# A gather of 32 tokens by four picks, its weighting on four column quarters, and an eighth ring slot

## The chip, the cores and the metric

The kernel runs on one core of a Trainium2 chip. The metric is the device time of one execution in microseconds. TensorE is called PE (PEld its weight loads), VectorE DVE, ScalarE ACT, GpSimd POOL and SyncE SP, as in the profile.

## The reference

A two-layer trunk over 512 prompt tokens and 8 single-token samples, width 1024, float32. Layer 0 has a gated delta rule and an SSD scan side by side, layer 1 a gated linear attention; each mixer is followed by a feed-forward part that looks up experts per token:

```python
def peer_ffn(h, w_q, keys1, keys2, u_tab, v_tab):
    ...
        q = (tb @ w_q).astype(f32).reshape(blk, PEER_HEADS, 2, half)
        s1 = jnp.einsum('thd,hnd->thn', q[:, :, 0], keys1.astype(f32))
        s2 = jnp.einsum('thd,hnd->thn', q[:, :, 1], keys2.astype(f32))
        ...
        top_s, top_j = lax.top_k(cand, PEER_TOPK)
        expert = jnp.take_along_axis(cand_idx, top_j, axis=-1)
        gate = jax.nn.softmax(top_s, axis=-1)
        pre = jnp.einsum('thkd,td->thk', u_tab[expert], tb).astype(f32)
        act = (jax.nn.gelu(pre) * gate).astype(tb.dtype)
        return jnp.einsum('thk,thkd->td', act, v_tab[expert])
```

With 8 heads and the 16 best experts of each, every token picks 128 experts of 16384, and for each pick a row of u (1024 numbers) and a row of v (1024 numbers) are read: 8 KB. The last norm's output and all final states of the mixers are outputs too.

## The kernel before

**Tiles and gathers.** The prompt is cut into four tiles of 128 tokens, so two layers have eight units (`UNITS`). A unit needs 128 x 128 picks. One gather is an indirect DMA from POOL that fetches 128 rows of the table `uv`, u and v side by side, one row per partition: 128 x 8 KB, 1.05 MB. A gather holds 64 tokens by two picks: partitions 0 to 63 hold one pick of 64 tokens, partitions 64 to 127 another pick of the same tokens. A unit thus has two sub-gather runs, `w` (`SUBS` is 16 in all), of 64 gathers each; 8 gathers for the samples are woven into each layer's last unit. In all there are 1040 gathers, numbered `g`, and every engine walks through them in the same order.

**One gather's way.** POOL waits until the ring slot is free (`v_done`) and issues (L599) into `ring`, which has `RING` = 7 slots. DVE (L2362) multiplies the u half with the tokens' rows in `htok`, which are laid out twice, once for each partition half, and sums to one number per partition. ACT makes the gelu, multiplies with the gate, and writes `diag`, a 128 x 64 weighting: column i holds the weights of token i's two rows. PE multiplies that weighting with the v half (`tile_v`), 512 columns to the lower 64 PSUM partitions and 512 to the upper 64, accumulating over the 64 gathers of the run. A float32 matmul is recorded as two passes. When PE has read the slot, `v_done` rises.

**Borders of runs.** At the end of a run ACT copies the sums out (`copy_out`, 2 gathers into the next run), PE transposes them (`turn`, at `TURN_AT` = 4), and DVE adds them to the residual xT (`add_out`, L2311, at the same 4). For the next run PE spreads 64 token rows over both partition halves (`fold_rows`), twice, and ACT copies each to `htok`.

**What runs beside.** The mixers, projections and choices of experts are generators (`Strand`), whose pieces are tied to gather numbers: after gather g an engine does all pieces whose slot has come. The projections read weight blocks of 512 KB, which SP loads to three slots of `wring`, 8 matmuls each; 4 or 5 matmuls go with one gather (`RATE`). A choice (`topk_step`) makes 139 small steps on DVE, 2 to 6 per gather, and ends in `fold_choice`, which copies the chosen rows and gates from a layout by token to that of the gathers. POOL can't begin a unit before its choice ends (`chosen`).

**Start and end.** Nothing can be gathered before layer 0's mixer is through for the first 256 tokens and the first choice is made, two heads at a time (`first_choice`, with a signal `first_picked` for each two heads). Then PE makes token rows of the first tiles (`first_rows`), ACT and POOL scale the next 256 tokens, and their projection begins beside the gathers. At the end the last run's sums are normed as rows (`last_tile`), the rest by columns in two blocks (`FINAL`), each stored by POOL.

Of the kernel before, what the change touches and what calls it, by code (L numbers as in the profile page):

```python
# [4 lines left out]
P = 128  # L5
# [11 lines left out]
RING = 7  # L17
# [3 lines left out]
STEPS = 139  # L21
# [57 lines left out]
SUBS = 2 * len(UNITS)  # L79
SUB_FIRST = [FIRST[w // 2] + PICKS[w // 2].index((UNITS[w // 2][1], HALF * (w % 2))) for w in range(SUBS)] + [FIRST[-1]]  # L80
# [8 lines left out]
COPY_AT, TURN_AT, FOLD_AT = 2, 4, 6  # L89
# [54 lines left out]
def fold_slot(w):  # L144
    at = SUB_FIRST[w - 1] + FOLD_AT
    if w > 2 and w % 2 == 0:
        v = [v for v in range(len(CHOICES)) if ROW_TILE[v] == w // 2 and CHOICES[v][1] != S][0]
        at = max(at, topk_slot(v, rows_off(v)) + 3)
    return at
# [44 lines left out]
def build_program(nc, io):  # L194
# [5 lines left out]
    with ExitStack() as ctx:  # L200
# [14 lines left out]
        iota = sb("iota", [P, TOPK])  # L215
# [10 lines left out]
        pack = sb("pack", [P, 176])  # L226
# [15 lines left out]
        diag = sb("diag", [P, DIAGS, HALF])  # L242
        folded = sb("folded", [P, HALF])
        h_s = sb("h_s", [P, KD, NS_TOK])
        picked = sb("picked", [P, 2, 2, HALF], u32)
        gates = sb("gates", [P, 2, 2, HALF])
# [157 lines left out]
        row_at, row_at_high = pack[:, 144:160], pack[:, 160:176]  # L404
# [8 lines left out]
        last_y = fin.take(D // 2)  # L413
        ln_row = fin.take(D // 2)
# [45 lines left out]
        def _(sp):  # L460
# [27 lines left out]
            for h in range(2):  # L488
                sp.dma_start(ln_row[HALF * h:HALF * h + HALF], io["ln_row"][:, 512 * h:512 * h + 512].to_broadcast([HALF, 512]))\
                    .then_inc(sem("ln_row_loaded"), 16)  # L490
            for h in range(2):
                sp.wait_ge(sem("h_ready"), LAST_NO + 2 + h)
                sp.dma_start(io["o_yt"][:, 256 * h:256 * h + 256], last_y[:, 256 * h:256 * h + 256]).then_inc(sem("rows_stored"), 16)
# [3 lines left out]
        def _(pool):  # L497
# [75 lines left out]
            def mixers():  # L573
# [3 lines left out]
                for p in range(2):  # L577
# [5 lines left out]
            pool.iota(iota[:, :], pattern=[[1, TOPK]], base=0, channel_multiplier=0,  # L583
                      allow_small_or_imprecise_dtypes=True).then_inc(sem("iota_ready"), 1)
            front = Strand(mixers())
            front.upto(-1)
            for u, (L, unit) in enumerate(UNITS):
                if u:
                    pool.wait_ge(sem("chosen"), 5 * L + unit + 1)
                for j, (t, k) in enumerate(PICKS[u]):  # L590
                    g = FIRST[u] + j
                    if u == 0 and k < HALF and k % TOPK == 0:
                        pool.wait_ge(sem("first_picked"), k // TOPK + 1)
                    if t == S:
                        pool.wait_ge(sem("tail_chosen"), L + 1)
                    index = tail_pick[:, k:k + 1] if t == S else picked[:, HSLOT[t], k // HALF, k % HALF:k % HALF + 1]
# [17 lines left out]
        def _(pe):  # L614
# [452 lines left out]
            def last_rows(g):  # L1067
                if g == ROWS_AT:
                    for h in range(2):
                        for c in range(4):  # L1070
                            last = mm(ps[HALF * h:HALF * h + HALF, 4, c * P:(c + 1) * P],
                                      xT[:, 4 * h + c, TILE_AT[3] + HALF:TILE_AT[3] + P], ident)
                    last.then_inc(sem("last_rows_mm"), 1)

            def turn(w):
                pe.wait_ge(sem("otok_ready"), w + 1)
                for c in range(4):
                    last = pe.transpose(ps[:, w % 2, c * P:(c + 1) * P],
                                        otok[:, 512 * (w % 2) + c * P:512 * (w % 2) + (c + 1) * P], ident)
# [1411 lines left out]
```

## Time and profile before

| | before |
|---|---|
| median of 3 runs | 3376.12 us (3372.03 to 3384.19) |
| the profiled execution's own time | 3373.29 us |
| span of its instructions | 3371.3 us |
| PE busy, share of the span | 2717.7 us, 81% |
| DVE busy | 2109.5 us, 63% |
| ACT busy | 1234.6 us, 37% |
| POOL busy | 1221.1 us, 36% |
| mean granted clock of PE | 0.84 |
| DMA: data, mean rate | 1225.87 MB, 364 GB/s |
| the gathers' issue to landing, median | 11.8 us |

A busy engine need not be the bound: PE's passes overlap and its clock is granted between two levels, 1.2 and 2.4 GHz (0.5 and 1.0 in the rows). The slices of the span matter more than the totals, since stages differ.

### The profile page before, as it was taken

What the parts mean: (1) busy time and instruction counts of PE and PEld (TensorE: products, weight loads), DVE (VectorE), ACT (ScalarE), POOL (GpSimd) and SP (SyncE); (2) the same over time, 40 slices, a digit from 0 to 9 for tenths busy, and PEclk for the clock granted to TensorE, in tenths of its full rate; (3) what the DMA queues carried; (4) which work ended last, traced back from release to release, by engine and by line L of the source; (5) the groups of instructions that cost most, each with busy time, mean ns of one, the idle gap of its engine ahead of it and who ended that gap; (6) DMA issues with size and microseconds to landing.
All of it is one profiled execution on the core that took longest, in us unless ns stands there. A gap on an engine that the chain in (4) does not pass through costs nothing.

```text
span 3371.3 us, 34626 instructions
## 1 busy us (share of the span) xinstructions
PE 2717.7 (81%) x11134; PEld 1372.6 (41%) x11134; DVE 2109.5 (63%) x4889; ACT 1234.6 (37%) x3752; POOL 1221.1 (36%) x1102
## 2 busy tenths in 40 slices
PE   8789996888988689788977789788788666666777
PEld 7767653444544145344523244344344111111133
DVE  4444688675656786565466785576556776754554
ACT  3211365442333343443333343532333343333332
POOL 0100133553433433334244433343333443433342
PEclk9989997997899689889987799797799676767676
DMA  4205698999999999999999999999999999999998
GB/s 158 75 7 192 232 402 328 392 389 377 411 406 398 391 418 383 383 377 383 413 421 421 393 413 400 376 388 422 378 412 384 390 419 421 376 422 422 421 417 333
DMA packets 186153, 1225.87 MB, mean 364 GB/s; under 512 B 21298, under 2 KB 24130, under 8 KB 50803
## 3 DMA queue, kind: packets, MB, share of 16 engines
q0 software_dynamic: 153024, 1115.00, 81.5%
q1 hardware_dynamic: 32946, 108.66, 8.5%
q8 instruction: 88, 1.44, 0.2%
q14 instruction: 95, 0.77, 0.1%
HBM read 1211.73 MB, written 11.84 MB: 363 GB/s over the span
## 4 chain that ended last, share of the span: by engine, by line
PE 47%; DMA 27%; DVE 15%; ACT 5%; issue 3%; DVEq 2%; POOL 1%; SPq 0%; POOLq 0%; ACTq 0%
PE ps L616 47%; DMA ring<-in_uv,picked 21%; DVE ring L2362 6%; DMA ring<-in_uv,tail_pick 4%; DVEq L2152 1%; ACT scratch L1209 1%; POOL ring L599 1%; ACT gated L1209 1%; ACT diag L1209 1%; DVE scratch L2103 1%; ACT L1209 1%; DMA scratch<-in_keys 1%; ACT act_v L1209 1%; DMA wring<-in_weights 0%; DVE scratch L2107 0%
## 5 line engine op out<-in xcount | busy, mean ns | idle before, releaser
L599 POOL DMA_INDIRECT ring<-in_uv,picked x1024 | 1143.5, 1117 | 1808.3 <-PE ps L616 1712.5
L616 PE MATMUL ps<-ring,diag 128*64 128x512 f32 x4096 | 1345.2, 751 | 490.1 <-ACT diag L1209 486.6
L2362 DVE SCALAR_TENSOR_TENSOR ring<-ring,htok 128x1024 f32<-128x1024 f32 x1024 | 1246.6, 1227 | 702.2 <-DMA ring<-in_uv,picked 697.6
L616 PE MATMUL ps<-hT,wring 128*128 128x256 f32 (+1 forms) x3200 | 797.0, 399 | 18.4 <-DVE hT L1603 8.8
L1209 ACT ACTIVATE act_v<-pre 128x1 f32<-128x1 f32 x1040 | 209.9, 202 | 1555.5 <-DVE ring L2362 1554.5
L616 PEld LDWEIGHTS ps<-ring,diag 128*64 128x64 f32 x4096 | 244.1, 156 | 1197.0 <-ACT diag L1209 1016.0
L616 PEld LDWEIGHTS ps<-hT,wring 128*128 128x128 f32 x3200 | 598.8, 194 | 323.2 <-issue 225.5
L1209 ACT ACTIVATE diag<-folded,gated 128x64 f32<-128x64 f32 x1024 | 356.1, 348 | 33.8 <-PE ps L616 0.4
L1209 ACT ACTIVATE gated<-act_v,gates 128x1 f32<-128x1 f32 x1024 | 301.6, 295 | 33.3
L616 PEld LDWEIGHTS ps<-scratch 128*128 128x128 f32 (+2 forms) x1428 | 207.1, 214 | 152.6 <-issue 89.6
L616 PE MATMUL ps<-scratch 128*128 128x128 f32 (+5 forms) x1428 | 244.2, 317 | 30.0 <-DVE scratch L1750 15.6
L1209 ACT ACTIVATE scratch<-ps 128x256 f32<-128x256 f32 (+5 forms) x118 | 64.8, 549 | 204.4 <-PE ps L616 203.9
L1209 ACT ACT_TABLE_LOAD x97 | 124.5, 1283 | 2.4 <-PEq L2468 0.7
L1640 DVE SCALAR_TENSOR_TENSOR keep<-keep,conv_w 128x256 f32<-128x256 f32 x120 | 58.2, 485 | 51.7 <-ACT keep L1209 43.4
L2362 DVE DVE_READ_ACCUMULATOR ring<-ring,htok 128x1 f32 x1024 | 84.5, 83 | 0.0
L525 POOL TENSOR_TENSOR scratch<-scratch,masks 128x512 f32<-128x512 f32 x18 | 25.0, 1398 | 151.0 <-DVE scratch L1727 140.7
L1209 ACT ACTIVATE keep<-ps 128x264 f32<-128x264 f32 (+4 forms) x147 | 43.4, 326 | 84.1 <-PE ps L616 83.9
L2154 DVE MAX8 scratch<-scratch 128x8 f32<-128x128 f32 (+1 forms) x168 | 35.4, 259 | 35.8 <-ACT scratch L1209 34.9
L616 PE MATMUL ps<-gated,ring 128*128 128x1 f32 x256 | 44.8, 305 | 15.6 <-ACT gated L1209 15.6
L616 PEld LDWEIGHTS ps<-gated,ring 128*128 128x128 f32 x256 | 43.4, 264 | 30.4 <-ACT gated L1209 29.6
L1623 DVE TENSOR_TENSOR xT<-ps,xT 128x256 f32<-128x256 f32 (+1 forms) x32 | 13.7, 428 | 59.5 <-PE ps L616 59.5
L1209 ACT ACTIVATE keep<-xT 128x256 f32<-128x256 f32 (+3 forms) x65 | 26.1, 401 | 61.5 <-DVE xT L1623 61.5
(342 smaller groups left out, 1716.5 us busy)
## 6 DMA issues: line engine op xcount, KB each, us to landing
wring<-in_weights SPq DMA_DIRECT2D x200, 512.0 KB, 7.8
ring<-in_uv,picked POOLq DMA_INDIRECT x1024, 11.8
scratch<-in_keys POOLq DMA_DIRECT2D x4, 1024.0 KB, 10.8
scratch<-in_s_gla POOLq DMA_DIRECT2D x4, 1024.0 KB, 12.3
out_o_gla<-scratch POOLq DMA_DIRECT2D x4, 1024.0 KB, 10.4
scratch<-in_s_dn POOLq DMA_DIRECT2D x1, 2048.0 KB, 12.8
scratch<-in_s_ssm POOLq DMA_DIRECT2D x1, 2048.0 KB, 17.1
out_o_dn<-scratch POOLq DMA_DIRECT2D x1, 2048.0 KB, 11.8
```

Of the source, the lines that this page charges most:

```text
L525: pool.tensor_tensor(nl[:, (6 * m + l - 1) % 4, :].rearrange("p (h i) -> p h i", h=4), nmat, mask4(LEVEL0 + l), ALU.mult).then_inc(sem(f"n ...
L599: pool.indirect_dma_start(out=ring[:, g % RING, :], out_offset=None, in_=io["uv"][L], in_offset=bass.IndirectOffsetOnAxis(ap=index, axis=0 ...
L616: return pe.matmul(out, lhsT, rhs, start=start, stop=stop)
L1209: return act.activation(out, in_, func, **k)
L1623: tt(x, ps[:, 2 + b % 2, 0:n], x, ADD).then_inc(sem("gemm_free"), 1)
L1640: last = stt(y, x[:, 3 - s:259 - s], conv_w[:, j, 3 - s:4 - s], y, MUL, ADD)
L2103: tt(e, posf[R, H].rearrange("p h (k a) -> p (h k) a", a=1).to_broadcast(full), each(iota[:, :] if step == 8 else row_at).to_broadcast(ful ...
L2152: dve.drain()
L2154: dve.max(vals[:, 0:8], src)
L2362: stt(x, x, 1.0, h, MUL, MUL, accum_out=pre[:, g % SMALL:g % SMALL + 1]).then_inc(sem("dotted"), 1)
```

## The change

A gather holds 32 tokens by four picks. There are 32 runs of 32 gathers. The weighting is 128 x 32, and four matmuls of 256 columns each go to the four 32-partition quarters of PSUM. Token rows are spread over four partition quarters; three half-row buffers (two in `htok`, one in half of `otok`) take the rows of 64 tokens each. `fold_choice` makes 16 copies where it made 4, in eight steps of a choice (146 steps instead of 139). The residual's add comes two gathers after the turn. The ring has eight slots; the room comes from the scratch for DMA descriptors, 8192 bytes per partition instead of 16384. The counting row `iota` is loaded with `pack` instead of made by POOL. The last run's rows and the norm blocks shrink and grow accordingly (256 and 224 tokens by columns, 32 by rows).

```diff
-RING = 7
+RING = 8
-STEPS = 139
+STEPS = 146
...
+FOLD = 4
+PART = P // FOLD
+NROUND = NPICK // FOLD
+HEAD_ROUNDS = 2 * TOPK // FOLD
+COLS = 1024 // FOLD
+SUBS = FOLD * len(UNITS)
...
-COPY_AT, TURN_AT, FOLD_AT = 2, 4, 6
+COPY_AT, TURN_AT, ADD_AT, FOLD_AT = 2, 4, 6, 8
...
+        half_rows = (htok[:, 0, 0:512], htok[:, 0, 512:1024], otok[:, 512:1024])
+        diag = sb("diag", [P, DIAGS, PART])
...
-        y_out = [fin.take(KD, n) for n in (256, 192, NS_TOK)]
-        FINAL = ((0, 256, 12, 784), (256, 192, 15, SUB_FIRST[15] + TURN_AT + 2))
+        y_out = [fin.take(KD, n) for n in (256, 224, NS_TOK)]
+        FINAL = ((0, 256, 24, 784), (256, 224, 31, SUB_FIRST[31] + ADD_AT + 2))
...
-                    if u == 0 and k < HALF and k % TOPK == 0:
-                        pool.wait_ge(sem("first_picked"), k // TOPK + 1)
+                    if u == 0 and k < NROUND and k % HEAD_ROUNDS == 0:
+                        pool.wait_ge(sem("first_picked"), k // HEAD_ROUNDS + 1)
...
+            def rows_of(bank, at):
+                for c in range(KD):
+                    last = mm(ps[HALF * (c // 4):HALF * (c // 4) + HALF, bank, (c % 4) * P:(c % 4 + 1) * P],
+                              hT[:, c, at:at + HALF], ident)
+                return last
+
             def first_rows():
                 pe.wait_ge(sem("score_ready"), score_no(0))
                 for b in range(2):
                     for c in range(KD):
-                        for s in range(2):
-                            last = mm(ps[HALF * s:HALF * s + HALF, 4 + 2 * b + c // 4, (c % 4) * P:(c % 4 + 1) * P],
-                                      hT[:, c, HALF * b:HALF * b + HALF], ident)
+                        for r in range(FOLD):
+                            last = mm(ps[PART * r:PART * r + PART, 4 + 2 * b + c // 4, (c % 4) * P:(c % 4 + 1) * P],
+                                      hT[:, c, PART * b:PART * b + PART], ident)
                     last.then_inc(sem("fold_mm"), 1)
-                for c in range(KD):
-                    last = pe.transpose(ps[:, c // 4, (c % 4) * P:(c % 4 + 1) * P], hT[:, c, P:2 * P], ident)
+                pe.wait_ge(sem("fold_ready"), 1)
+                for bank, at in ((0, HALF), (1, P), (4, P + HALF)):
+                    last = rows_of(bank, at)
                 last.then_inc(sem("htok_mm"), 1)
...
-            def fold_rows(w, rows):
-                for s in range(2):
-                    last = mm(ps[HALF * s:HALF * s + HALF, w % 2, :], ident[:, HALF * (w % 2):HALF * (w % 2) + HALF], rows)
+            def fold_rows(w, h):
+                pick = ident[:, HALF * h + PART * (w % 2):HALF * h + PART * (w % 2) + PART]
+                for r in range(FOLD):
+                    last = mm(ps[PART * r:PART * r + PART, w % 2, :], pick, half_rows[w // 2 % 3])
                 last.then_inc(sem("fold_mm"), 1)
...
             def tile_v(g, w, k):
                 d, at = TILE_G.index(g) % DIAGS, D
-                for h in range(2):
-                    last = mm(ps[HALF * h:HALF * h + HALF, w % 2, :], diag[:, d, :],
-                              ring[:, g % RING, at + 512 * h:at + 512 * h + 512], k % HALF == 0, k % HALF == HALF - 1)
+                for h in range(FOLD):
+                    last = mm(ps[PART * h:PART * h + PART, w % 2, 0:COLS], diag[:, d, :],
+                              ring[:, g % RING, at + COLS * h:at + COLS * h + COLS], k % NROUND == 0, k % NROUND == NROUND - 1)
                 last.then_inc(sem("v_done"), 1)
...
+            def fold_choice(to, what, slot, g0, g1, subs=range(FOLD)):
+                v = ids[:, what, :].rearrange("p (g s j) -> p g s j", s=FOLD, j=HEAD_ROUNDS)
+                for b in subs:
+                    for r in range(FOLD):
+                        cp(to[PART * r:PART * r + PART, slot, b, g0 * HEAD_ROUNDS:g1 * HEAD_ROUNDS]
+                           .rearrange("p (g j) -> p g j", j=HEAD_ROUNDS), v[PART * b:PART * b + PART, g0:g1, r, :])
...
-                elif i == 138:
-                    if u:
-                        fold_choice(picked, 0, HSLOT[t], 0, PH // 2)
-                    fold_choice(gates, 1, HSLOT[t], 0, PH // 2)
-                    signal("chosen")
+                elif i >= 138:
+                    b = (i - 138) % FOLD
+                    if i >= 138 + FOLD:
+                        fold_choice(gates, 1, HSLOT[t], 0, PH // 2, (b,))
+                    elif u:
+                        fold_choice(picked, 0, HSLOT[t], 0, PH // 2, (b,))
+                    if i == STEPS - 1:
+                        signal("chosen")
...
-                    if g == SUB_FIRST[w] + TURN_AT and w:
+                    if g == SUB_FIRST[w] + ADD_AT and w:
                         add_out(w - 1)
...
-    nc = bacc.Bacc("TRN2", target_bir_lowering=False, num_devices=1)
+    nc = bacc.Bacc("TRN2", target_bir_lowering=False, num_devices=1, dynamic_dma_scratch_size=8192)
```

## Rows read from the trace of the kernel before

**Rows 1.** The page's 40 slices of 84.28 us: GB/s that the DMA engines moved.

```profile
GB/s 158 75 7 192 232 402 328 392 389 377 411 406 398 391 418 383 383 377 383 413 421 421 393 413 400 376 388 422 378 412 384 390 419 421 376 422 422 421 417 333
```

**Rows 2.** The waits: who waited for whom, us in total, times, longest.

```profile
POOL ring L599 <- PE ps L616: 1730.9, 890, 30.7
...
DVE ring L2362 <- DMA ring<-in_uv,picked: 697.6, 570, 12.3
```

**Rows 3.** Stretches: length, busy us per engine, granted clock, DMA share, GB/s.

```profile
628.00:734.00 106.00, 87.10 (x495) 48.09 (x495) 80.92 (x129) 42.53 (x131) 58.48 (x47) 0.95 0.98 390
2154.00:2262.00 108.00, 91.76 (x421) 46.99 (x419) 75.98 (x135) 48.95 (x136) 44.02 (x40) 0.87 0.98 375
2942.00:3142.00 200.00, 135.47 (x348) 24.51 (x348) 99.35 (x163) 69.74 (x246) 76.15 (x81) 0.69 1.01 421
```

**Rows 4.** The gather's line in those stretches: duration ns; issue to landing.

```profile
L599 POOL DMA_INDIRECT ring<-in_uv,picked x41: 932/964/1985, 627.8 to 733.7; - x41
...
DMA to landing us min/median/max: 5.6/8.7/13.8
...
L599 POOL DMA_INDIRECT ring<-in_uv,picked x40: 932/937/1912, 2153.7 to 2259.6; - x40
...
DMA to landing us min/median/max: 5.6/8.3/12.2
...
L599 POOL DMA_INDIRECT ring<-in_uv,picked x81: 936/936/1292, 2942.0 to 3141.6; - x81
...
DMA to landing us min/median/max: 11.5/13.1/14.4
```

**Rows 5.** PE in order of time, a projection and the end: start, us.

```profile
396.22 1.08 PE L616 MATMUL ps<-ring,diag 128*64 128x512 f32 x4
397.23 2.05 PE L616 MATMUL ps<-hT,wring 128*128 128x264 f32 x8
...
3344.65 1.97 PE L616 MATMUL ps<-ring,diag 128*64 128x512 f32 x4 [0.51 <-ACT diag L1209]
```

**Rows 6.** PE and POOL in a long stall; last, the idle time before.

```profile
1512.34 6.45 PE L616 MATMUL ps<-scratch,oneh 128*8 128x256 f32 x16 [3.73 <-ACT scratch L1209]
...
1520.09 2.87 POOL L599 DMA_INDIRECT ring<-in_uv,picked  x1 [9.83 <-PE ps L616]
```

**Rows 7.** PE before the gather phase: whole-array passes, then 64-column passes.

```profile
302.26 7.07 PE L616 MATMUL ps<-hT,wring 128*128 128x256 f32 x32
...
346.02 3.71 PE L616 MATMUL ps<-masks,hT 128*64 128x128 f32 x64 [0.47 <-ACT scratch L1209]
```

**Rows 8.** Stretches as in rows 3: PE's work and granted clock.

```profile
396.00:403.00 7.00, 7.00 (x31) 3.57 (x29) 4.24 (x13) 4.26 (x10) 1.87 (x2) 1.00 0.84 306
1680.00:1764.00 84.00, 65.41 (x258) 26.06 (x256) 49.71 (x129) 30.78 (x101) 33.22 (x35) 0.84 1.01 420
2016.00:2100.00 84.00, 77.55 (x307) 42.15 (x307) 51.21 (x96) 28.33 (x94) 32.64 (x26) 0.98 0.99 400
```

**Rows 9.** DVE, ACT and POOL in order of time at the start.

```profile
317.99 0.71 DVE L2129 CAST picked<-ids 64x16 uint32<-64x16 f32 x4
...
384.48 0.20 ACT L1209 ACTIVATE act_v<-pre 128x1 f32<-128x1 f32 x1
...
387.79 0.97 POOL L599 DMA_INDIRECT ring<-in_uv,picked  x1 [30.73 <-PE ps L616]
```

**Rows 10.** Groups of instructions: busy us, mean ns, idle before, its releasers.

```profile
L599 POOL DMA_INDIRECT ring<-in_uv,picked x1024 | 1143.5, 1117 | 1808.3 <-PE ps L616 1712.5 <-issue 59.7 <-DVEq L1553 35.9
...
L1209 ACT ACTIVATE htok<-ps 128x512 f32<-128x512 f32 x28 | 16.2, 579 | 0.2 <-PE ps L616 0.2
...
L2311 DVE TENSOR_TENSOR xT<-xT,ps 128x512 f32<-128x512 f32 x15 | 10.3, 687 | 59.8 <-PE ps L1078 59.8
```

**Rows 11.** DVE's dots: duration ns min/median/max, first and last start.

```profile
L2362 DVE SCALAR_TENSOR_TENSOR ring<-ring,htok x1024: 1149/1225/2815, 374.6 to 3355.3; 128x1024 f32<-128x1024 f32 x171
```

**Rows 12.** PE's projection weight loads after 385 us: one for each pass.

```profile
L616 PEld LDWEIGHTS ps<-hT,wring 128*128 128x128 f32 x2240 | 412.8, 193 | 276.2 <-issue 219.1 <-DVE hT L1603 1.8
```

More of the change, by code:

```diff
@@ L145, in fold_slot @@
     at = SUB_FIRST[w - 1] + FOLD_AT
-    if w > 2 and w % 2 == 0:
-        v = [v for v in range(len(CHOICES)) if ROW_TILE[v] == w // 2 and CHOICES[v][1] != S][0]
+    if w > 2 and w % FOLD == 0:
+        v = [v for v in range(len(CHOICES)) if ROW_TILE[v] == w // FOLD and CHOICES[v][1] != S][0]
         at = max(at, topk_slot(v, rows_off(v)) + 3)
@@ L1068, in last_rows @@
                 if g == ROWS_AT:
[L1069 to L1072, printed above, removed]
+                    for c in range(2):
+                        for h in range(FOLD):
+                            last = mm(ps[PART * h:PART * h + PART, 4, c * P:(c + 1) * P],
+                                      xT[:, 2 * h + c, TILE_AT[3] + P - PART:TILE_AT[3] + P], ident)
                     last.then_inc(sem("last_rows_mm"), 1)
@@ L1132, in choice @@
                         pe.wait_ge(sem("score_ready"), score_no(u))
-                        for c in range(KD):
-                            last = pe.transpose(ps[:, 4 + c // 4, (c % 4) * P:(c % 4 + 1) * P], hT[:, c, at:at + P], ident)
+                        for h in range(2):
+                            last = rows_of(4 + h, at + HALF * h)
                         last.then_inc(sem("htok_mm"), 1)
@@ L1201, in _ @@
             pe.wait_ge(sem("rows_squared"), 1)
-            for s in range(2):
-                last = mm(ps[HALF * s:HALF * s + HALF, 4, 0:1], folded[:, :], row_sum[:, 0:1])
+            for h in range(FOLD):
+                last = mm(ps[PART * h:PART * h + PART, 4, 0:1], folded[:, :], row_sum[:, 0:1])
             last.then_inc(sem("last_rows_mm"), 1)
@@ L1278, in query_copies @@
                     f(htok[:, 2, :].rearrange("p (b i) -> p b i", b=2), ps[:, 6:8, :], ACT.Copy).then_inc(sem("fold_ready"), 1)
-                    f(htok[:, 0, :].rearrange("p (b i) -> p b i", b=2), ps[:, 0:2, :], ACT.Copy).then_inc(sem("htok_ready"), 1)
+                    for half, bank in ((1, 0), (2, 1), (3, 4)):
+                        last = f(half_rows[half % 3], ps[:, bank, :], ACT.Copy)
+                    last.then_inc(sem("htok_ready"), 1)
                     for group in range(PH // GROUP - 1):
@@ L1482, in choice @@
                         act.wait_ge(sem("htok_mm"), ROW_TILE[u])
-                        act.wait_ge(sem("fold_mm"), 4 * ROW_TILE[u] - 2)
-                        last = f(htok[:, 0, :].rearrange("p (b i) -> p b i", b=2), ps[:, 4:6, :], ACT.Copy)
+                        act.wait_ge(sem("fold_mm"), 2 * (FOLD * ROW_TILE[u] - 3))
+                        for h in range(2):
+                            last = f(half_rows[(2 * ROW_TILE[u] + h) % 3], ps[:, 4 + h, :], ACT.Copy)
                         if t == 2:
@@ L1536, in _ @@
                         act.wait_ge(sem("last_rows_mm"), 1)
-                        f(last_y, ps[:, 4, :], ACT.Copy).then_inc(sem("last_rows"), 1)
+                        f(last_y, ps[:, 4, 0:COLS], ACT.Copy).then_inc(sem("last_rows"), 1)
             front.upto(END - 1)
@@ L1583, in first_norm @@
                 dve.wait_ge(sem("base_loaded"), 32)
-                for r in (slice(0, HALF), slice(HALF, P)):
+                for r in (slice(at, at + PART) for at in range(0, P, PART)):
                     cp(folded[r], ident[r, r])
```

81 lines of the change are left out of this document (34 added, 47 removed).

## The prediction

> **What bounds the kernel now.** I read the page's slices first, then the waits, then the gather's own line stretch by stretch, then PE's and DVE's order of time where the slices sag.
>
> The slices [rows 1] show what the kernel lives from: the gathers' bandwidth. From the sixth slice on, the DMA moves 328 to 422 GB/s. It stands at 417 to 422 wherever hardly anything but gathers runs, and several slices repeat 421 to 422, so I take 421 as full. Over the sixth to the thirty-ninth slice (34 slices of 84.28 us, mean 398) the time that a steady 421 would save is the sum of 84.28 x (1 - x/421) = 154 us; 145 us of it lies in the 20 slices under 410. That is the ceiling for any change that only feeds the DMA better.
>
> Who starves it? The waits [rows 2] say that POOL stood 1730.9 us before the gather's line for the matmul that frees its slot: seven slots, always all taken. How deep the queue is follows from two answers [rows 3, 4]: gathers issued in a stretch, and the median time from issue to landing. Full stretch: 81 gathers in 200 us, one per 2.47 us, each 13.1 us under way, so 13.1/2.47 = 5.3 in flight, 421 GB/s. Poor stretches: 41 in 106 us (2.59), 8.7 us: 3.4 in flight, 390 GB/s; 40 in 108 us (2.70), 8.3 us: 3.1 in flight, 375 GB/s. The missing two slots hold gathers that have landed and wait for DVE, ACT or PE. So the rate depends on how many of seven slots are in flight, and a slot is held by compute until PE's matmul has read it.
>
> PE holds it longest in the projections: one gather's v passes from 396.22 to 397.23, then eight projection passes for 2 us [rows 5], so 3.0 us per gather with PE full. The longest stalls are in-order waits: PE sits in head sums from 1512.34 for 6.45 us, and POOL gets its next slot after 9.83 us of idleness [rows 6].
>
> **The change, part by part.** *The weighting.* One gather's v product is now 2 x 2 passes of 512 columns on two column halves. A whole-array pass of 256 columns takes 7.07/32 = 0.221 us [rows 7], so four lone passes of 512 would take 1.77 us; they take 1.01 from start to start (396.22 to 397.23 [rows 5], granted clock 1.00 [rows 8]): two halves do run together. In the kernel's last stretch one takes 1.97 [rows 5]. After it there are 4 x 2 passes of 256 columns. Four quarters together: 2 x 0.221 = 0.44 us; two at a time: 0.88; one at a time: 1.77. No row has a 32-column weighting, so 0.44 to 1.77 is the bound; nearest is the 64-column row, where all tiles that exist ran together, so I take 0.5 with some issue cost. Issue itself is cheap enough: 64 passes of 128 columns on two halves took 3.71 us, 58 ns each with their weight loads [rows 7], and eight such make 0.46. A projection slot then needs 2.0 + 0.5 = 2.5 us of PE instead of 3.0.
>
> *The eighth slot.* If it is always in flight, 3.4 becomes 4.4 and 3.1 becomes 4.1. Between (3.4, 390) and (5.3, 421) a straight line gives 406 and, from 375, about 400 GB/s; the 20 slow slices, mean 385, at 403 save 20 x 84.28 x (1 - 385/403) = 76 us. If it helps once per burst, it is one gather of 2.47 us in each of those slices, 50 us. If it only waits in SBUF, nothing; with the shorter v, at most the 145. I take 65 for slot and weighting together (0 to 145).
>
> *The folds of the choice.* A copy per 64-partition quadrant pair becomes one per 32 partitions and sub-gather: 76 copies become 304. Four of 16 columns took 0.71 us [rows 9], so one costs 0.18; 228 more make 41 us of DVE. Sixty lie in the start, the rest (24 a choice, 4.3 us) in eight steps just where DVE is already late. DVE waits for DMA 697.6 us in all [rows 2], which covers most of it; uncovered it is 41 us. I take 10 (0 to 41).
>
> The trace has 1117 ns as the mean of a gather's issue on POOL, while POOL idles for 1808.3 us before it [rows 10]: a longer issue is covered. The Trainium skill (SBUF — State Buffer, Who interferes with whom) has copies and casts of VectorE lock GpSimd out of the SBUF port it writes descriptors through. By that rule each of the 228 copies could hold an issue, 41 us more at most, which would make the sum -15.5 in place of -56.5; the trace shows stretched issues (mean 1117 ns against a floor of 932) but room behind each.
>
> *The start.* The first gathers go out after one group's cast; 12 more casts delay them by 2.1 us, all four groups and the gates DVE's first dot by about 11. ACT's first gelu came at 384.48, 10 us after the first dot's start [rows 9, 11], so nearly all of it is covered. The row products grow from 64 passes in 3.71 us to 128 (3.7 to 7.4 us), and three 64-column row sets (48 passes, 2.8 us) replace eight transposes; ACT, POOL's scaling and the first projection blocks wait behind them, and POOL's next gather, 30.73 us idle at 387.79 [rows 9], comes 4 us later. One more gather has landed by then: -2.5. Sum +1.5 (-5 to +8).
>
> *Sub-gather borders* double from 15 to 31. Folding costs ACT 0.58 us twice per border, and DVE waited 59.8 us for 15 turns, 4.0 each [rows 10]. The add moves two gathers (5 us) behind the turn, so I take 0: the wait should vanish; if it stayed at 4.0 for all 31, it were 124 instead of 60, +64 of a DVE that has slack. PE's 16 more pairs of folds (some 0.9 us each) lie in its freed half microsecond per gather.
>
> *Store and end.* The second output block leaves after the last gather instead of 30 gathers before it: its 768 KB, 1.9 us at 421 GB/s, leave the gathers' stream. The last v products take 1.97 us [rows 5]; half of it goes. Together -3 (-5 to 0).
>
> *Half the scratch.* No row shows POOL waiting for descriptor room; a gather's issue is at 0.94 us, its floor, with 5.3 in flight [rows 4]. I take 0, the full ring's own row. If room for the ring lacked, the depth would fall; at 3.1 in flight the whole gather phase would run at 375 instead of 398: +6%, 180 us.
>
> Sum: -65 + 10 + 1.5 + 0 - 3 = -56.5 us. The profiled execution took 3373.29 us by its own time (span 3371.3); the median of the runs is 2.8 above it, 3376.12. So 3316.8 by the one, **3320** by the median.
>
> **Rivals.** *The slot waits in SBUF.* Where DVE or PE is the bound for long, an eighth landed gather changes nothing. For it: the bursts are long [rows 6]. Against: 8.3 us of landing time shows the ring empties first. Gain 10 or so: 3365.
>
> *PE's quarters run one after another.* This ends on the other side. v at 1.77 makes a projection slot 3.8 us against 3.1 that the DMA needs for a gather and half a weight block (1.31 MB at 421 GB/s); 2240 passes from there on [rows 12] are 280 slots: +0.7 each, 196, less 40 for the slot elsewhere: 3530. It decides from 3.1 - 2.0 = 1.05 us per v on. Against it: the two halves.
>
> *The clock falls.* With v halved PE idles more. Busy time by granted clock gives work at full clock: 2016 to 2100, 77.55 x 0.98 = 76 of 84 us; 1680 to 1764, 65% at a clock of 0.84 [rows 8]. A projection stretch, less 26 gathers x 0.5 us, stands at 75%, so near 0.9. Under 2.5/3.1 = 0.8 PE would be the bound: at 0.7, 3.6 us a slot, +140 less 56: 3460.
>
> *DVE turns late.* All copies and all turn waits on the path: 41 + 64 - 65: 3416.
>
> *The DMA is at its limit already.* If the mean of 398 GB/s were all that HBM gives beside the other traffic, the same bytes would take the same 3376. Against it stand whole slices at 421 [rows 1]. The Trainium skill (DMA: Bandwidth & Descriptors, Where 436 GB/s comes from) lets HBM reads of a core bind near 358 GB/s. By that rule no gather could come faster and the time would stay 3376; the trace disagrees by whole slices at 421.
>
> **How the numbers follow.** Forecast 0.70, its own range 3285 to 3350. Slot waits in SBUF 0.13 (half of it a gain over the bound, half none), quarters 0.04, clock 0.05, DVE 0.06, DMA limit 0.02. A measurement tells 0.3%, 10 us, from no change. Faster: 0.70 + 0.06 = 0.76; same 0.06 + 0.02 + a little of the DVE case, 0.10; slower 0.14. The range reaches down to the 76 and more of a slot always in flight (3270) and up past no change to a small loss (3385), leaving some 0.15 above and little below.
>
> **What would show it.** Right: slices under 410 GB/s rise to some 405 and more; landing times in the poor stretches grow from 8 to 11 us at more GB/s; a v product takes 0.5 to 0.6 us start to start at full clock; L2311's wait per add falls from 4.0 us to under 1. Wrong: landing times unchanged (slot held by compute); v above 1 us; a granted clock under 0.8 in the projections; DVE's dots late at the ends of choices and borders; POOL's idle time before the gather no longer ended by PE.

## The result and the profile after

The changed kernel takes 3360.5 us (median of 6 runs, 3359.53 to 3367.96) against 3376.77 before: a ratio of 0.9958, 95% interval 0.9945 to 0.9971. That is 14 us faster (0.42%; 1% is 33.8 us here, and ratios of other runs are turned into microseconds in the same way). The forecast was 56 us. The direction held, but the size is a quarter: the time lies outside the forecast's own range (3285 to 3350) and inside the outer one (3270 to 3385), next to the 3365 of the rival in which the slot waits in SBUF. The profiled execution took 3366.39 us by its own time, span 3364.3.

Line numbers have moved: PE's helper L616 is L619 now, ACT's L1209 is L1220, the gather L599 is L602, the dot L2362 is L2377, the add L2311 is L2326. The page's slices, 84.28 us long before and 84.11 after: PE's granted clock in tenths, first before, then after, and GB/s after, to be read beside [rows 1].

```profile
PEclk9989997997899689889987799797799676767676
...
PEclk9889996886788588768966789767689555555566
...
GB/s 159 75 1 169 258 418 331 368 382 401 412 411 417 390 419 361 394 361 374 419 420 421 399 414 409 401 338 405 382 419 406 388 419 421 383 421 421 421 421 349
```

The mean granted clock over the run is 0.753, where it was 0.84. The mean over the sixth to the thirty-ninth slice is 399 GB/s, where it was 398. Not the whole row rose: some slices did (the tenth from 377 to 401, the thirteenth from 398 to 417, the twenty-sixth from 376 to 401), others fell (the sixteenth from 383 to 361, the eighteenth from 377 to 361, the twenty-seventh from 388 to 338). The waits, beside [rows 2]:

```profile
POOL ring L602 <- PE ps L619: 1662.5, 838, 30.3
...
DVE ring L2377 <- DMA ring<-in_uv,picked: 638.9, 523, 12.2
```

POOL still waits for PE. Whether the gains and the losses have one cause is seen when two stretches are set side by side, gather by gather. First a projection, gathers 720 to 739 by their landing; then the scan of layer 1, gathers 600 to 659 by their issue; last 17 and 24 us inside the latter. Columns as in [rows 3]; before:

```profile
2518.90:2589.10 70.20, 68.27 (x296) 40.69 (x296) 41.32 (x141) 24.25 (x84) 25.01 (x23) 1.00 0.98 372
...
2153.70:2318.40 164.70, 135.43 (x626) 69.05 (x624) 110.96 (x199) 65.03 (x193) 67.88 (x65) 0.85 0.99 390
2194.00:2211.00 17.00, 17.00 (x109) 11.27 (x109) 11.69 (x23) 5.92 (x21) 6.55 (x6) 1.00 0.99 391
```

and after:

```profile
2521.00:2586.20 65.20, 64.37 (x430) 42.77 (x428) 40.75 (x139) 23.30 (x81) 24.34 (x22) 1.00 1.01 402
...
2143.90:2321.30 177.40, 140.41 (x900) 90.47 (x900) 112.91 (x203) 68.57 (x208) 70.32 (x65) 0.66 0.93 365
2187.00:2211.00 24.00, 24.00 (x119) 18.70 (x112) 10.79 (x21) 5.22 (x19) 5.88 (x6) 0.50 0.87 332
```

The projection gains, as was forecast: 5 us less for 20 gathers, 402 GB/s for 372, full clock. (Counted by the issue of the same gathers it is 74.2 and 73.7 us, at 383 and 404 GB/s, so the size hangs on where one cuts.) The scan takes 12.7 us longer for its 60 gathers, and its clock is 0.66 instead of 0.85. PE in order of time at that place, after the change:

```profile
2176.25 1.08 PE L619 MATMUL ps<-ring,diag 128*32 128x256 f32 x8 [2.15 <-ACT diag L1220]
...
2187.64 3.78 PE L619 MATMUL ps<-scratch 32*128 32x256 f32 x8
2191.35 1.08 PE L619 MATMUL ps<-ring,diag 128*32 128x256 f32 x8
2192.36 3.62 PE L619 MATMUL ps<-scratch,state 128*128 128x32 f32 x16
2195.92 1.08 PE L619 MATMUL ps<-ring,diag 128*32 128x256 f32 x8
```

and before:

```profile
2196.40 1.99 PE L616 MATMUL ps<-scratch 32*128 32x256 f32 x8
2198.32 1.08 PE L616 MATMUL ps<-ring,diag 128*64 128x512 f32 x4
2199.33 1.97 PE L616 MATMUL ps<-scratch,state 128*128 128x32 f32 x16
2201.23 1.08 PE L616 MATMUL ps<-ring,diag 128*64 128x512 f32 x4
```

The same scan matmuls take 3.62 to 3.78 us where they took 1.97 to 1.99, and the halved v product takes 1.08 again. PE is full for 24 us, at half clock: a gather costs 4.6 us of PE there, 2.9 before. Its last idle time before that, 2.15 us, ended at 2176.25; the clock was 1.00 from 2180 to 2185 and 0.50 from 2187 on, so here it fell while PE was busy.

The second loss is on DVE: the copies of a choice, before and after (busy us, mean ns).

```profile
L2129 DVE CAST picked<-ids 64x64 uint32<-64x64 f32 (+1 forms) x44 | 8.3, 188 | 1.3
...
L2129 DVE COPY gates<-ids 64x64 f32<-64x64 f32 x32 | 6.2, 195 | 0.5
```

```profile
L2143 DVE CAST picked<-ids 32x32 uint32<-32x32 f32 (+1 forms) x176 | 35.5, 202 | 4.5
...
L2143 DVE COPY gates<-ids 32x32 f32<-32x32 f32 x128 | 23.4, 183 | 4.0 <-issue 0.2
```

That is 58.9 us for 14.5: 44.4 more, about as sized (41). At the end of the fourth choice DVE and then PE show what follows from them:

```profile
1278.79 1.71 DVE L2143 CAST picked<-ids 32x32 uint32<-32x32 f32 x8
1280.57 1.53 DVE L2143 COPY gates<-ids 32x32 f32<-32x32 f32 x8
1282.12 1.23 DVE L2377 SCALAR_TENSOR_TENSOR ring<-ring,htok 128x1024 f32<-128x1024 f32 x1
...
1283.44 1.71 DVE L2143 COPY gates<-ids 32x32 f32<-32x32 f32 x8
...
1286.88 1.76 DVE L2258 MEMSET scratch<- 128x2048 f32 x1 [0.38 <-issue]
```

```profile
1281.75 1.99 PE L619 MATMUL ps<-hT,wring 128*128 128x256 f32 x8
1289.13 2.05 PE L619 MATMUL ps<-scratch 128*128 128x128 f32 x8 [5.39 <-ACT scratch L1220]
1291.11 1.08 PE L619 MATMUL ps<-ring,diag 128*32 128x256 f32 x8
1292.12 3.50 PE L619 MATMUL ps<-hT,wring 128*128 128x256 f32 x8
```

Up to 3.3 us of copies go with one dot, so landed gathers wait; the sample choice's first step (the MEMSET) stands behind the copies, ACT's next step behind the MEMSET, and PE, in order, idles 5.39 us for ACT, with v products queued behind. It then runs at half clock: a projection block takes 3.50 us.

### The profile page after: what moved, and what is told of

Its sections match the earlier page's. It is cut to its first block, busy times and chain, and to the rows that moved or that the text cites. A ratio compares the mean times of both kernels' runs of the same rounds, so it can differ in the third digit from the quotient of the medians.

```text
span 3364.3 us, 44515 instructions
## 1 busy us (share of the span) xinstructions
PE 2389.2 (71%) x15852; PEld 1424.6 (42%) x15852; DVE 2153.0 (64%) x5135; ACT 1221.9 (36%) x3808; POOL 1240.6 (37%) x1101
## 4 chain that ended last, share of the span: by engine, by line
PE 35%; DMA 32%; DVE 20%; ACT 6%; issue 3%; DVEq 3%; POOL 1%; SPq 0%; ACTq 0%; POOLq 0%
PE ps L619 35%; DMA ring<-in_uv,picked 28%; DVE ring L2377 8%; DVEq L2166 2%; ACT scratch L1220 1%; ACT L1220 1%; POOL ring L602 1%; ACT gated L1220 1%; ACT diag L1220 1%; DMA scratch<-in_keys 1%; DMA out_o_gla<-scratch 1%; DVE scratch L2117 1%; ACT act_v L1220 1%; DVE keep L1654 1%; ACT keep L1220 1%
## 5 line engine op out<-in xcount | busy, mean ns | idle before, releaser
L602 POOL DMA_INDIRECT ring<-in_uv,picked x1024 | 1167.9, 1141 | 1730.5 <-PE ps L619 1599.9
L2377 DVE SCALAR_TENSOR_TENSOR ring<-ring,htok 128x1024 f32<-128x1024 f32 x1024 | 1247.7, 1230 | 644.1 <-DMA ring<-in_uv,picked 638.9
L619 PE MATMUL ps<-ring,diag 128*32 128x256 f32 x8192 | 861.9, 508 | 760.9 <-ACT diag L1220 744.7
L619 PE MATMUL ps<-hT,wring 128*128 128x256 f32 (+1 forms) x3200 | 810.7, 404 | 19.4 <-DVE hT L1617 8.7
L1220 ACT ACTIVATE act_v<-pre 128x1 f32<-128x1 f32 x1040 | 209.8, 202 | 1590.2 <-DVE ring L2377 1589.2
L619 PEld LDWEIGHTS ps<-ring,diag 128*32 128x32 f32 x8192 | 195.8, 125 | 1271.8 <-ACT diag L1220 1095.9
L619 PEld LDWEIGHTS ps<-hT,wring 128*128 128x128 f32 x3200 | 607.1, 197 | 233.4 <-issue 129.5
L1220 ACT ACTIVATE diag<-folded,gated 128x32 f32<-128x32 f32 x1024 | 329.0, 321 | 34.2 <-PE ps L619 0.7
L1220 ACT ACTIVATE gated<-act_v,gates 128x1 f32<-128x1 f32 x1024 | 301.6, 295 | 33.2
L619 PE MATMUL ps<-scratch 128*128 128x128 f32 (+5 forms) x1428 | 273.6, 343 | 51.1 <-ACT scratch L1220 29.7
L619 PEld LDWEIGHTS ps<-scratch 128*128 128x128 f32 (+2 forms) x1428 | 233.0, 240 | 133.1 <-issue 67.1
L1220 ACT ACTIVATE scratch<-ps 128x256 f32<-128x256 f32 (+5 forms) x118 | 64.6, 547 | 187.2 <-PE ps L619 186.3
L2377 DVE DVE_READ_ACCUMULATOR ring<-ring,htok 128x1 f32 x1024 | 83.4, 81 | 0.0
L619 PE MATMUL ps<-gated,ring 128*128 128x1 f32 x256 | 49.6, 323 | 24.6 <-ACT gated L1220 24.6
L1220 ACT ACTIVATE keep<-ps 128x264 f32<-128x264 f32 (+4 forms) x147 | 42.9, 322 | 59.9 <-PE ps L619 59.9
L619 PEld LDWEIGHTS ps<-gated,ring 128*128 128x128 f32 x256 | 48.2, 289 | 33.1 <-ACT gated L1220 33.1
L619 PE MATMUL ps<-htok,masks 128*32 128x512 f32 x320 | 60.8, 844 | 0.0
L619 PE MATMUL ps<-keep,masks 8*128 8x256 f32 (+7 forms) x128 | 38.4, 439 | 29.7 <-DVE keep L1584 27.3
```

The costliest lines, as they stand in the source:

```text
L602: pool.indirect_dma_start(out=ring[:, g % RING, :], out_offset=None, in_=io["uv"][L], in_offset=bass.IndirectOffsetOnAxis(ap=index, axis=0 ...
L619: return pe.matmul(out, lhsT, rhs, start=start, stop=stop)
L1220: return act.activation(out, in_, func, **k)
L2377: stt(x, x, 1.0, h, MUL, MUL, accum_out=pre[:, g % SMALL:g % SMALL + 1]).then_inc(sem("dotted"), 1)
```

## The experiments

Three theories went in. **A**: the short product lets PE idle, its clock falls, and other PE work gives the gain back. **B**: the eighth slot mostly holds gathers that have landed. **C**: the copies make DVE late. Each kernel is compared with the kernel before on the same chip, so it is the ratios that are set side by side, not the medians.

**The slot alone.** Ring and scratch alone did not build and gave no time; the counting row goes along because it frees a semaphore.

```
-RING = 7
+RING = 8
...
-        row_at, row_at_high = pack[:, 144:160], pack[:, 160:176]
+        row_at, row_at_high, iota = pack[:, 144:160], pack[:, 160:176], pack[:, 176:192]
...
-    nc = bacc.Bacc("TRN2", target_bir_lowering=False, num_devices=1)
+    nc = bacc.Bacc("TRN2", target_bir_lowering=False, num_devices=1, dynamic_dma_scratch_size=8192)
```

> The kernel before with the ring at 8 slots, the scratch at 8192 bytes and the counting row loaded with its table (which frees a semaphore for the slot); the v product, the folds and the copies are those of before. With seven slots the short product came out 17 us over the kernel before, with eight 17 us under it, so the slot is worth some 33 us beside the short product. Theory A (the short product and its 228 copies cost time, the slot gives it): 3340 to 3350 us, clock 0.82 or more, faster than the whole change. Theory B (the slot pays only together with a product that frees slots sooner): 3360 to 3375 us.

Measured: 3357.6 us, 0.9937 (0.9921 to 0.9953), 21 us faster, clock 0.84. That is between the theories. By the ratios it is more than the whole change gives, so the other parts together cost 7 us; the two intervals overlap a little, so that cost is hardly told from nothing.

**Seven slots in the changed kernel** (`RING = 7`, all else as changed).

> The changed kernel with seven ring slots, all else as changed (the short v product, the copies, half the scratch). Theory A: the short product costs about as much by the clock as it gives, 3375 to 3390 us, clock 0.75. Theory B: the slot gave nothing, so 3362 us, as the changed kernel. Theory C: 3375 to 3385 us, with DVE's dots late at the ends of choices.

Measured: 3395.62 us, 1.0059 (1.0036 to 1.0081), 20 us slower than before and above the ranges of all three theories. With the short product the slot is worth 34 us, with the long one 21: the parts do not simply add up. Short product, copies and borders without the slot are a loss. B, taken as "the slot gives nothing", falls.

**PE filled at every gather.**

```
+            def keep_busy(w):
+                for h in range(FOLD):
+                    mm(ps[PART * h:PART * h + PART, w % 2, COLS:2 * COLS], ident[:, 0:PART],
+                       masks[:, 0:2, :].rearrange("p a c -> p (a c)"), False, False)
...
+                        if k % NROUND:
+                            keep_busy(w)
                         pe.wait_ge(sem("weighed"), TILE_G.index(g) + 1)
                         tile_v(g, w, k)
```

> The changed kernel in which PE makes eight more passes of 256 columns ahead of its wait for a gather's weighting, into a part of the bank that nobody reads; the output is that of the reference. PE does as much work per gather as before the change, but the ring slot is freed by the short product. Theory A: the mean granted clock comes back to 0.83 or more, the stretch at 2187 to 2211 us no longer runs at 0.50, and the time falls to 3335 to 3350 us. Theory B: the time stays at 3360 or rises with PE's work, up to 3375 us. Theory C: 3360 to 3370 us.

Measured: 3363.32 us, 0.9959 (0.9944 to 0.9973), clock 0.856. The clock came back and the time did not move: A's time missed, and the ranges of B and C held. By stretches it is a sum of both signs: gathers 320 to 399 and 600 to 659 became 15 and 16 us shorter, gathers 200 to 239 and 720 to 739, in projections, 5 and 7 us longer; the latter had the full clock already.

**Filled where the clock was low, and the control.** The same fill at gathers 40 to 119, 320 to 399 and 600 to 659 only; and, as a control, only where the clock was high or the DMA full.

```
-                        if k % NROUND:
+                        if k % NROUND and (40 <= g < 120 or 320 <= g < 400 or 600 <= g < 660):
...
+                        if k % NROUND and (180 <= g < 320 or 400 <= g < 440 or 540 <= g < 580 or 700 <= g < 760):
```

> The changed kernel with the eight filling passes of 256 columns ahead of the wait for the weighting at gathers 40 to 119, 320 to 399 and 600 to 659 alone, where the trace of the changed kernel has a granted clock of 0.64 to 0.85 and PE 80% busy; nowhere else. Filling at every gather gave nothing in all, but those stretches were 35 us shorter, and projections at full clock were longer by as much. Theory A (clock): the gain stays and the loss goes, 3330 to 3342 us. If the filled stretches were short by chance or for another reason, 3355 to 3365 us.

> The control: the changed kernel with the same eight filling passes at gathers 180 to 319, 400 to 439, 540 to 579 and 700 to 759 alone, where PE already runs at a clock of 0.84 to 1.00 in projections (or the DMA is at 421 GB/s). Theory A: no clock to win, and where PE is full each fill of some 0.5 us goes on the path; filling at every gather cost 5 us at 200 to 239 and 9 us at 720 to 759: 3370 to 3380 us, slower than the changed kernel's 3361. If a fill helps as such: 3345 us or less.

Measured: 3338.33 us, 0.9873 (0.9854 to 0.9892), 29 us less than the changed kernel by ratio; the control 3374.93 us, 0.9991 (0.9977 to 1.0006), 11 us more than the changed kernel. The stretch of gathers 600 to 659 in the filled kernel:

```profile
2129.20:2294.20 165.00, 135.21 (x1311) 83.38 (x1311) 112.58 (x203) 68.55 (x208) 73.55 (x66) 0.83 0.99 388
```

177.4 us at 0.66 have become 165.0 at 0.83, with 8 more passes per gather. The scan's matmuls, which took 3.78 and 3.62 us in the changed kernel, are back at their time before (the rows with `masks` are the fill):

```profile
2176.20 1.99 PE L619 MATMUL ps<-scratch 32*128 32x256 f32 x8
2178.12 0.64 PE L619 MATMUL ps<-masks 128*32 128x256 f32 x8
2178.57 0.61 PE L619 MATMUL ps<-ring,diag 128*32 128x256 f32 x8
2179.12 1.97 PE L619 MATMUL ps<-scratch,state 128*128 128x32 f32 x16
```

The projection of gathers 720 to 739 in the control:

```profile
2514.00:2585.30 71.30, 71.30 (x569) 47.21 (x570) 40.47 (x140) 21.92 (x78) 21.52 (x20) 1.00 0.97 364
```

65.2 us have become 71.3: PE was full at full clock, and the fill lies on the path. So the fill helps through the clock, and A holds as far as the clock goes. Two things in it are not shown: that idling as such lowers the clock, as in the scan PE was full when it fell, and that all 29 us are the change's own loss. By landing, the three filled stretches took 645 us before, 644 with the slot alone, 665 in the changed kernel and 631 filled; the fill was not run on the kernel before, and it lifts the clock past what that had (gathers 360 to 379: 0.84 before, 0.95 filled).

**The copies spread, the signal earlier, the sample choices later.**

```
-    return 5 + i // TOPK_AT[u][1]
+    return 5 + min(i, 138) // TOPK_AT[u][1] + max(0, i - 137)
...
-                    if i == STEPS - 1:
+                    if i == (141 if u else STEPS - 1):
                         signal("chosen")
...
-TOPK_AT = [(-1, 1, -1), (0, 3, 127), (195, 3, 255), (256, 4, 383), (298, 6, 440),
-           (435, 2, 519), (521, 4, 647), (715, 3, 775), (777, 2, 890), (856, 6, 960)]
+TOPK_AT = [(-1, 1, -1), (0, 3, 127), (195, 3, 255), (256, 4, 383), (302, 6, 440),
+           (435, 2, 519), (521, 4, 647), (715, 3, 775), (777, 2, 890), (862, 6, 960)]
```

> The changed kernel with one copying step of a choice for each gather (four copies, 0.8 us) instead of two to six steps. Theory C: DVE's lateness at the ends of choices goes (the burst at 1279 to 1303 us loses 2 instead of 7 us of transfer, five such ends), 3345 us. Theory A and B: within 5 us of the changed kernel, 3360 us, clock 0.75.

> The changed kernel with the signal that a unit's picks are chosen sent after the four steps that copy picks, ahead of the four that copy gates. Spreading the copies delayed that signal and cost 25 us, POOL waiting for it up to 11.8 us at a unit's first gather. Theory C: some of that wait is in the changed kernel too, 3350 to 3356 us. Theory A alone: within 3 us of the changed kernel, 3358 to 3363 us.

> The changed kernel with the two sample choices begun 4 and 6 gathers later (slots 302 and 862), past the end of the choice ahead of them, which has 7 steps more than before. Theory C, as the trace now shows it (PE waits in order for a step of the sample choice that stands on DVE behind the copies): the idle time of PE at 1284 to 1289 us and the stretches at gathers 300 to 320 and 860 to 880 shorten by 4 to 5 us each, 3350 to 3354 us. Theory A alone: 3361 us.

Measured: spread 3386.61 us, 1.0028 (1.0013 to 1.0044), 24 us worse than the changed kernel; earlier signal 3361.77 us, 0.9957 (0.9942 to 0.9972), nothing; sample choices later 3355.09 us, 0.9925 (0.9908 to 0.9942), 11 us better. Spreading missed its expectation by the sign. The choice then ends five or six gathers later, past the point where POOL wants the next unit's picks, and PE's stall behind the sample choice grew to 11.41 us. The waits of the spread kernel:

```profile
POOL ring L602 <- DVEq L1567: 69.9, 4, 38.4
```

Without spreading this wait occurs once, at the start (37.9 us), which is why the earlier signal had nothing to win. Moving the sample choices past the copies (3355 us, 1 above its expected range) removed PE's stall: their first product follows at 1293.40 without a wait.

**Copies of gates twice, and left out.** Twice adds a `drain`, a wait for DVE's work to end, before the second set. Left out means from the third choice on, so that later units weight with the gates of earlier ones.

```
                         fold_choice(gates, 1, HSLOT[t], 0, PH // 2, (b,))
+                        dve.drain()
+                        fold_choice(gates, 1, HSLOT[t], 0, PH // 2, (b,))
...
+                        if u < 2:
                             fold_choice(gates, 1, HSLOT[t], 0, PH // 2, (b,))
```

> The changed kernel in which each of the four steps that copy gates does its copies twice: 16 more copies of 0.2 us for each of eight choices, 26 us of DVE. Theory C with the copies' whole time on the path: 3380 to 3387 us. With the copies covered but for the border to the sample choices: 3363 to 3370 us. Covered throughout: 3358 to 3363 us.

> The changed kernel without the copies of gates from the third choice on (six choices, 96 copies, 17 us of DVE by 0.18 us each); the later units then weight with gates of earlier ones, which changes the values and no shape or order. If the copies stand on the path one to one, as copying twice suggests (22 us for 23 us of DVE): 3342 to 3347 us, a ratio of 0.991. If only the second set of copies met a late DVE and the first is covered: 3355 to 3361 us, a ratio of 0.995.

Measured: twice 3385.98 us, 1.0024 (1.0012 to 1.0035), 22 us more than the changed kernel for 22.8 us of copies; left out 3351.15 us, 0.9917 (0.9895 to 0.9940), 14 us less for 17.6 us, between its two expectations. C holds: most of a copy's time ends in the total, upwards and downwards. How much is less sure. Copying twice also delays the signal that a unit's picks are chosen, and POOL waits for it in two places more than in the changed kernel:

```profile
POOL ring L602 <- DVEq L1567: 47.8, 3, 37.9
```

At gathers 256 and 776 that is 4.98 us each, and the stretches of 20 gathers there are 3 us longer each than in the changed kernel. Without these 6 us, 16 of 22.8 are left. So seven to ten tenths of a copy's time reach the total; as an estimate, 31 to 43 us of the 44.4 us of further copies (the 14 us have an interval of some 9 us to either side).

**Together.** Fill where cold and later sample choices; then with half the fill (`range(FOLD // 2)`); then also the gates of seven choices copied by ScalarE.

```
+                    for b in range(FOLD):
+                        yield gates_at(u, b)
+                        act.wait_ge(sem("chosen"), u + 1)
...
+                        for r in range(FOLD):
+                            f(gates[PART * r:PART * r + PART, HSLOT[t], b, :].rearrange("p (g j) -> p g j", j=HEAD_ROUNDS),
+                              rows[PART * b:PART * b + PART, :, r, :], ACT.Copy)
```

> The changed kernel with the filling passes at gathers 40 to 119, 320 to 399 and 600 to 659, and with the sample choices 4 and 6 gathers later. If the two causes are independent, their gains over the changed kernel (27 and 8 us by the ratios 0.9873, 0.9925 and 0.9958) add up: 35 us, so 3327 to 3333 us, a ratio of 0.985. If both removed the same wait: 3338 us, a ratio of 0.987.

> As the run with fill and later choices, but with four filling passes instead of eight. If what counts is that PE is kept from idling enough to hold the full clock, half of the fill gives less: the clock in those stretches lies between 0.66 and 0.90, and the time between 3330 and 3353 us. If the fill helps by its mere presence ahead of the product (an order of waits), half of it gives as much or more, since it costs PE half: 3325 to 3330 us.

> The version with half fill where cold and later sample choices, in which ScalarE makes seven choices' copies of gates (112, four a gather, after the signal that picks are chosen), so that DVE has 20 us less and each choice ends four steps sooner. If DVE's time at the ends of choices is what the copies cost: 3303 to 3314 us, a ratio of 0.978 to 0.981 against 0.983 without. If the copies were covered once the sample choices are moved: 3320 to 3326 us.

Measured: 3325.15 us, 0.9841 (0.9823 to 0.9859); half the fill 3323.63 us, 0.9834 (0.9819 to 0.9850); with ScalarE 3312.12 us, 0.9815 (0.9793 to 0.9837). The two gains add up (54 us, 29 and 11 on top of 14). Half the fill is enough: the clock in gathers 600 to 659 is 0.84 with it (163.4 us). The expectation had less clock and 3330 us or more from half the fill, and the time that came fits its other case, an order of waits; since the clock did not fall, this run does not tell the two apart. The control and the scan's rows above do. The last step is 11 us by medians, but the intervals overlap, so its size is unclear. This version is 62 us faster than the kernel before.

**Half the scratch, and six slots,** both on the kernel before.

> The kernel before with 8192 bytes of scratch instead of 16384 and nothing else. By the forecast (no wait of POOL for descriptor room): 3371 to 3382 us, a ratio of 0.998 to 1.002. If the smaller scratch holds issues up and hides part of the slot's worth: 3387 to 3430 us, a ratio over 1.004.

> The kernel before with six slots. If the time falls in a straight line with slots, as the forecast read it from stretches: the seventh slot is worth 50 to 76 us, as the eighth was put, 3427 to 3453 us. If its worth falls off with each slot (the eighth gave 21): 3400 to 3427 us. If a slot is worth the same 21 us whichever it is: 3393 to 3400 us.

Measured: half the scratch 3377.45 us, 1.0006 (0.9994 to 1.0018), nothing; six slots 3443.48 us, 1.0194 (1.0171 to 1.0216). The seventh slot is worth 65 us, which is in the range of the straight line, the eighth 21 (34 with the short product): worth falls off from the one to the other.

## Why the prediction missed its size, step by step

**What bounds the kernel**: right. POOL waits longest for PE after the change as before, and slots, DVE and PE each moved the time through it.

**The weighting**: right in its own duration. PE in order of time at the first gathers:

```profile
391.08 1.08 PE L619 MATMUL ps<-ring,diag 128*32 128x256 f32 x8 [2.77 <-ACT diag L1220]
392.09 3.89 PE L619 MATMUL ps<-scratch 128*128 128x128 f32 x24
395.90 0.64 PE L619 MATMUL ps<-ring,diag 128*32 128x256 f32 x8
396.47 2.05 PE L619 MATMUL ps<-hT,wring 128*128 128x264 f32 x8
```

From start to start 0.57 us at full clock, 1.01 at half; four quarters run together, and the rival that has them one after another is out. The projection stretch above gained 5 us for 20 gathers, where 0.5 us for each would be 10; at 3.26 us per gather it stands near the 3.1 that the prediction gives the DMA there.

**The eighth slot**, 50 to 76 us if it is always in flight or helps once a burst: mis-sized. The line between stretches fits the size of the seventh slot (65 us) and not of the eighth (21). The median from issue to landing goes 10.4, 11.8, 13.6 us with 6, 7, 8 slots and the long product; a slot adds one period of a gather to the loop, 2981/1040 = 2.9 us (first to last dot of [rows 11]). Of that the eighth slot spends 1.8 in flight, and the seventh spent 1.4, so over the whole run the eighth waits in SBUF no more than the seventh did. What differs is where. In the scan, gathers 600 to 659, the median goes from 8.9 to 9.1 us and the time from 164.7 to 164.5: there the eighth slot waits landed, the first rival whole, while the seventh gave 10 us (175.2 with six). (The prediction's "missing two slots" are nearer four in its poor stretches, 7 less 3.4 and 3.1.) Where the DMA is full, gathers 900 to 979, the median goes from 13.0 to 15.4 us and the time from 200.0 to 198.9: there the slot is in flight and wins next to nothing. The line put it in flight in every slow slice and left its worth the same.

**The clock**: the step that failed first. The rival looked for a clock under 0.8 in the projections alone and got 0.05. In the projection above it is 1.00. It fell in the scan, 0.85 to 0.66 over gathers 600 to 659, for which the prediction has no term. There the longer v product, or passes put in its place, held the full level, and without them it fell. [rows 8] had the sign of it: a stretch whose PE work would fill 65% at full clock stood at 0.84, and in the last stretch of [rows 5] the product ran at half clock already. Filling brought 29 us. The Trainium skill (TensorE: Matmul & The Clock Gate, HAM oscillation — how this bites in real kernels) describes a loop whose matmul group is shorter than the wait that follows, so that each group begins slow, and advises to arrange the work so that PE keeps its full clock. The fill agrees with the advice (0.66 to 0.83 in the scan). The picture of a wait before each slow group does not fit the scan: the clock fell some 10 us after PE's last idle time and stayed at 0.50 through 24 us of work, and not the shortened group paid but its neighbours, 3.6 us for 2.0.

**The folds of the choice**: the second failed step. The 228 copies were sized well (41, measured 44.4), but the cover was not: DVE's waits for DMA (697.6 us [rows 2]) lie elsewhere than the ends of choices; over 1272 to 1296 us DVE is busy for 20.53 of 24 us. I took 10; the copies cost 31 to 43 by the estimate above. Some 11 of them come by way of PE's stall behind the sample choice. The Trainium skill (SBUF — State Buffer, Who interferes with whom) says that copies and casts can hold up GpSimd's descriptor writing. In the runs an issue lasts 1146, 1141 and 1138 ns on average with 208, 304 and 432 copies, and 1137 with the 76 of the slot alone: no such cost shows here. That the prediction's sum by this rule, -15.5, lies beside the measured -14 is chance.

**Start, borders, store, scratch**: start, store and scratch were small as forecast, the borders on DVE too. POOL's gather that stood idle 30.73 us at 387.79 [rows 9] comes at 392.95, 5 us later (forecast 4). The add's wait:

```profile
L2326 DVE TENSOR_TENSOR xT<-xT,ps x31: 403/417/422, 502.1 to 3278.6; 128x256 f32<-128x256 f32 x31
its engine sat idle before it (us, times) until:
  PE ps L1088: 29.5, 6
```

29.5 us for 31 adds, 1.0 each instead of 4.0: nearly gone, as said. From the last dot to the end 16.0 us became 14.3 (the output block that moved holds 224 tokens, 896 KB, and not the 768 KB of the sum, which is 0.3 us). Half the scratch costs nothing. On PE the borders were mis-sized. The prediction counts 16 more pairs of folds at 0.9 us, some 14 us; each pair also has 16 passes for 8, and the folds' busy time went from 35.4 to 90.1 us, first before, then after:

```profile
L616 PE MATMUL ps<-htok,masks 128*64 128x512 f32 x112 | 35.4, 715 | 0.1
...
L619 PE MATMUL ps<-htok,masks 128*32 128x512 f32 x320 | 60.8, 844 | 0.0
L619 PE MATMUL ps<-otok,masks 128*32 128x512 f32 x160 | 29.3, 814 | 0.0
```

How much of this reaches the total no run tells.

**The sum.** Forecast: -65 for slot and weighting, +10 copies, -1.5 for the rest. Measured: slot -21; short product, copies and the rest together +7. With 31 to 43 for copies and 29 for the clock, what is left for the short product, the folds on PE and the rest is 7 - 29 - (31 to 43), some -53 to -65. That is a difference of runs, not a run of its own; it takes the fill's gain as the clock's cost and the parts as independent, which the two worths of the slot, 21 and 34, show to be rough. By this estimate slot and short product were worth more than forecast, and two costs, one sized at a quarter to a third and one without a term, came to 50 to 62 us more than forecast, of which the larger gain made up 9 to 21. The sign that was named for a right forecast, landing times of 11 us at more GB/s in the poor stretches, failed too: at 628 to 734 us 10.0 (over the gathers whose landing the trace has), and 378 GB/s instead of 390.

## What to carry to other kernels

When a PE step that is repeated between waits gets shorter, cost what the other work in its neighbourhood takes at half clock, stretch by stretch, from the granted clock before; if it falls, passes that nobody reads, ahead of the wait and only in the stretches where the clock is low, can pay for themselves. Ask of hidden work not whether its engine idles on the whole but whether it idles at that place, and what stands in order behind it on other engines. A slot's worth is read neither from a line through stretches nor from the slot before it (65 and 21 us here), but from a run with that slot alone, and from where it would be in flight while the DMA is not full.

## What the runs showed of the hardware

Eight passes of 128 x 256 float32 columns on four 32-column quarters take 0.57 us from start to start at full clock, 71 ns a pass, against 221 ns for a lone whole-array pass [rows 7]. The granted clock can stand at 0.50 for 24 us while PE is busy, by the profile without a gap, and with eight more passes per gather the same scan ran at 1.00 there (20 us, 2169.5 to 2189.5 of the filled kernel). And time that is added to DVE as 0.18 us copies, at the ends of choices in a kernel where DVE is 64% busy, reached the total to seven tenths or more.
